# Three expert weight loads of a decoder trunk: sixteen partitions of each leave as two transfers of their own

## The chip, the cores and the metric

One core of a Trainium2 chip runs the whole kernel. The metric is the device time of one execution in microseconds (us). The kernel before took 1204.89 us in the median of 3 runs, from 1203.92 to 1206.35 us.

## What is computed

A decoder trunk of two layers on 256 tokens of width 1024, all in float32, and a last RMSNorm. Layer 0 has sliding-window attention and a dense SwiGLU; layer 1 has stick-breaking attention and a mixture of experts. Only the mixture of experts is touched here, cut to what matters:

```python
def swiglu(h, w_gate, w_up, w_down):
    return (jax.nn.silu(h @ w_gate) * (h @ w_up)) @ w_down

def moe_swiglu(h, router, w_gate, w_up, w_down):
    # top-2-of-8 routing: combine has two nonzero weights for each token
    ...
    for e in range(N_EXPERTS):
        out = out + combine[:, e:e + 1].astype(t.dtype) * swiglu(t, w_gate[e], w_up[e], w_down[e])
```

`w_gate` and `w_up` of an expert are 1024 x 3584, `w_down` is 3584 x 1024. The eight experts together are 352 MB of weights that come from HBM once.

## The kernel before

The last two thirds of the span are the mixture of experts. It goes through **items**, one for each expert, in an order that the router's counts give (`item_expert`). Even items are heavy (three chunks of 32 tokens, `CHUNKS`), odd ones light (two, `LIGHT`). An item needs 12 **loads** (`LOADS`): four of the gate weights, four of the up weights, four of the down weights. A load is 128 partitions by 7168 float32 values, 28,672 bytes to a partition and 3584 KB in all. A load has the number m from 0 to 11 in its item i, so (m, i) = (1, 2) is the second gate load of item 2.

The loads go round six buffers, `slots[0]` to `slots[5]` (`slot_of`); 12 loads to an item mean that load (1, i) is always in slot 1. All of them are issued by SyncE (SP) in `expert_loads` (lines 940 to 973), in the order in which TensorE (PE) uses them, and each issue waits until the load that had the slot before has been multiplied: `load_used` (line 763) waits on `loads_used`, or, for the last load of a gate, up or down group, on the bank that its last matmul fills. Loads 6 to 20 of the whole sequence (`HALVED`) go out as two halves of the columns; the three loads that the change touches, numbers 25, 37 and 49, are not among them. The last item's down loads go out in parts (`parted`).

A load that is neither halved nor parted is one transfer, and its landing adds 16 to the semaphore of its slot:

```python
load_used(sp, *load_before(m, i))
slot, arrived = slots[n], load_full[n]
sp.dma_start(slot[:, here:SLOT], src[:, here:SLOT]).then_inc(arrived, 16)
```

On PE, `load` (line 2452) waits for `load_full[n]` before the first matmul on a slot, `gate_or_up` (line 2470) runs the matmuls of the gate and up loads, and `expert_down` (line 2527) those of the down loads. All matmuls are recorded under line 1948, that of a helper.

Of the kernel before, what the change touches and what calls it, by code (L numbers as in the profile page):

```python
# [15 lines left out]
P = 128  # L16
SEQ, D = 256, 1024
TB = SEQ // P
DT = D // P
# [130 lines left out]
def load_end(m, i):  # L150

    kind = LOAD_ENDS[m]
    if kind == "y":
        return ("y", 1) if chunks(i) == CHUNKS else ("light y", 0)
    return kind, 2 * chunks(i) - 1
# [4 lines left out]
def slot_of(m, i):  # L160

    return FILL_ORDER[(min(i, E - 1) * LOADS + m if isinstance(i, int) else (E - 1) * LOADS + m) % SLOTS]
# [6 lines left out]
def parted(i):  # L169

    return not isinstance(i, int) or i >= E - 1
# [5 lines left out]
def halved(m, i):  # L177

    return isinstance(i, int) and i * LOADS + m in HALVED


def refilled_in_halves(m, i):

    return isinstance(i, int) and i * LOADS + m + SLOTS in HALVED


def load_before(m, i):

    if isinstance(i, int):
        i, m = divmod(i * LOADS + m - SLOTS, LOADS)  # L190
        return m, i
    if m >= SLOTS:
        return m - SLOTS, i
    return m + (LOADS - 1 - m) // SLOTS * SLOTS, i - 1


def landed(m, i, k):

    if k is None:
        return 16 * ((i * LOADS + m) // SLOTS + 1)  # L200
    uses = sum(slot_of(n, E - 1) == slot_of(m, E - 1) for n in range(LOADS))
    return k * (16 * uses) + 16 * (((E - 1) * LOADS + m) // SLOTS + 1 - uses)
# [263 lines left out]
def build(nc, a):  # L466

    ctx = ExitStack()
    with ctx:
# [3 lines left out]
        def sem(name):  # L473
            return ctx.enter_context(nc.semaphore(name))
# [179 lines left out]
        loads_used = sem("loads_used")  # L654
        half_full = [sem(f"half_full{n}") for n in range(SLOTS)]
        halves_used = sem("halves_used")
        scattered = sem("scattered")
        hidden_ready = sem("hidden_ready")
        x_in_banks = sem("x_in_banks")
# [81 lines left out]
        def full(eng, key, i=None):  # L741
            b, n, _ = USES[key]
            eng.wait_ge(psum_full[b], ahead_of(i, FILLS[b], LIGHT_FILLS[b]) + (n + 1 + moved(key, b, i) - none_back(b, i))
                        if looped(key) else n + 1)
            return bank[:, b, :]
# [18 lines left out]
        def load_used(eng, m, i):  # L764
            if m in LOAD_ENDS:
                full(eng, load_end(m, i), i)
            else:
                eng.wait_ge(loads_used, i * LOAD_COUNTED[-1] + LOAD_COUNTED[m])
# [91 lines left out]
        def _(sp):  # L860
# [66 lines left out]
            def slot_clear(n):  # L927

                if n in (1, 2):
                    full(sp, ("oT1", 0))  # L930
                    full(sp, ("oT1", FT // 2 - 1))
                    if n == 2:
                        used(sp, N_MOE - RAW + 1)
                elif n == 3:
                    used(sp, N_MOE - 2)
                elif n == 4:
                    used(sp, N_MOE - 1)
                elif n == 5:
                    full(sp, "quad logits")

            def expert_loads(e, i):
                for m in range(LOADS):
                    n = slot_of(m, i)
                    here = 0
                    if isinstance(i, int) and i * LOADS + m < SLOTS:
                        slot_clear(n)
                    elif halved(m, i):
                        sp.wait_ge(halves_used, i * LOADS + m - SLOTS + 1)
                        here = TILE
                    else:  # L950
                        load_used(sp, *load_before(m, i))
                    slot, arrived = slots[n], load_full[n]
                    if m < 2 * PAIRS:
                        kind, u = ("gate", "up")[m // PAIRS], m % PAIRS
                        src = a["moe_w_" + kind][0][bass.ds(e, 1), u * 2 * P:(u + 1) * 2 * P, :].rearrange(
                            "o (p r) f -> (o p) (r f)", r=2)
                        if here:
                            sp.dma_start(slot[:, 0:here], src[:, 0:here]).then_inc(half_full[n], 16)
                            load_used(sp, *load_before(m, i))
                        sp.dma_start(slot[:, here:SLOT], src[:, here:SLOT]).then_inc(arrived, 16)  # L960
                        continue
                    w = a["moe_w_down"][0][bass.ds(e, 1), :, :].rearrange("o (p r) d -> (o p) (r d)", p=P)
                    c0 = (m - 2 * PAIRS) * SLOT
                    if parted(i):
                        j = m - 2 * PAIRS
                        signals = [arrived] + [part_full[r] for r, (group, part) in LAST_PARTS.items() if group == j]
                        for first, last, signal in zip(LAST_CUTS[j], LAST_CUTS[j][1:], signals):
                            sp.dma_start(slot[:, first:last], w[:, c0 + first:c0 + last]).then_inc(signal, 16)
                        continue
                    if here:  # L970
                        sp.dma_start(slot[:, 0:here], w[:, c0:c0 + here]).then_inc(half_full[n], 16)
                        load_used(sp, *load_before(m, i))
                    sp.dma_start(slot[:, here:SLOT], w[:, c0 + here:c0 + SLOT]).then_inc(arrived, 16)

            def expert_of(n):

                return sp.value_load(item_expert[0:1, n], min_val=0, max_val=E - 1)

            expert_loads(0, 0)
            sp.wait_ge(order_ready, 1)  # L980
            for n in range(1, E):
                expert_loads(expert_of(slice(n, n + 1)), n)
# [3 lines left out]
            with sp.If(items > E):  # L986
                with sp.Fori(E, items, E) as before_pass:
                    with sp.Fori(0, E) as n:
                        expert_loads(expert_of(bass.ds(n, 1)), before_pass + n)
# [956 lines left out]
        def _(pe):  # L1946
# [505 lines left out]
            def load(m, i, k):  # L2452

                n = slot_of(m, i)
                if halved(m, i):
                    pe.wait_ge(half_full[n], 16 * ((i * LOADS + m) // SLOTS))
                pe.wait_ge(load_full[n], landed(m, i, k))
                return slots[n]

            def half_done(ins, m, i):  # L2460

                if refilled_in_halves(m, i):
                    ins.then_inc(halves_used, 1)
# [6 lines left out]
            def gate_or_up(kind, m0, i, k):  # L2470
# [14 lines left out]
                for u in range(joint):  # L2485
                    if kind == "u" and u == 1 and chunks(i) < CHUNKS:
                        results_back(i)
                    w = load(m0 + u, i, k)
                    for r in range(2):
                        for b in parts:  # L2490
                            ins = part(b, 2 * u + r, w[:, r * TILE:(r + 1) * TILE])
                        if r == 0:
                            half_done(ins, m0 + u, i)
                    load_done(ins, m0 + u)
                if joint < PAIRS:
                    w = load(m0 + joint, i, k)
                    for b in parts:
                        for r in range(2):
                            ins = part(b, 2 * joint + r, w[:, r * TILE:(r + 1) * TILE])
                            if r == 0 and b == parts[-1]:  # L2500
                                half_done(ins, m0 + joint, i)
                    load_done(ins, m0 + joint)
# [118 lines left out]
```

## Time and profile before

| what | value |
|---|---|
| median of 3 runs | 1204.89 us (1203.92 to 1206.35) |
| the profiled execution's own time | 1205.94 us |
| its span, first to last instruction | 1204.1 us |
| PE busy | 1181.5 us (98%) |
| DMA packets | 419.27 MB, mean 348 GB/s |
| of these, SyncE's hardware queue | 417.17 MB, 64080 packets |
| mean granted TensorE clock | 0.995 of full speed |

The span starts at 0 with the first instruction. The first expert load is issued at 338.74 us. A busy PE in these views means that matmuls were in its pipeline, not that it ran at its peak; the DMA share is the mean over 16 DMA engines.

### The profile page before, as it was taken

The numbers are of one execution on the slowest core, as the hardware profiler recorded it, in microseconds if no ns is written. First come the engines' busy times: TensorE is split into PE (matmuls) and PEld (weight loads), VectorE is DVE, ScalarE is ACT, GpSimd is POOL, SyncE is SP. The second block draws the span as 40 slices with busy tenths as digits, with TensorE's granted clock in tenths as the row PEclk, the third lists the DMA queues.
The fourth block names the chain that finished last, engine by engine and source line by source line (L and its number), as shares of the span: only waits on it lengthen the run. The fifth ranks groups of instructions, "written<-read, shape, count | busy, mean of one in ns | idle before, by whom it ended". The sixth has DMA issues, their size and how long they took to land.

```text
span 1204.1 us, 20636 instructions
## 1 busy us (share of the span) xinstructions
PE 1181.5 (98%) x9328; PEld 616.9 (51%) x9328; DVE 388.4 (32%) x679; ACT 246.7 (20%) x363; POOL 18.2 (2%) x28
## 2 busy tenths in 40 slices
PE   9999999999999999999999999999999989999996
PEld 7878888889877433343333333433423333333332
DVE  6977666667775402012001201200210200021131
ACT  6675434354554010000010000001001000101101
POOL 3000000000010000000000000000000000000000
PEclk9999999999999999999999999999999999999999
DMA  9445665475548999999999999999999999999995
GB/s 320 154 140 175 194 193 185 130 244 175 178 173 350 424 425 410 403 418 434 427 434 428 428 434 427 430 431 428 430 430 430 429 429 433 427 430 430 429 421 221
DMA packets 64648, 419.27 MB, mean 348 GB/s; under 512 B 3222, under 2 KB 37376, under 8 KB 49840
## 3 DMA queue, kind: packets, MB, share of 16 engines
q1 hardware_dynamic: 64080, 417.17, 85.1%
q8 instruction: 74, 1.21, 0.4%
q10 hardware_dynamic: 272, 0.57, 0.2%
q0 software_dynamic: 208, 0.20, 0.1%
q14 instruction: 14, 0.11, 0.0%
HBM read 416.86 MB, written 1.06 MB: 347 GB/s over the span
## 4 chain that ended last, share of the span: by engine, by line
PE 84%; DMA 8%; DVE 3%; issue 2%; ACT 1%; POOL 1%; SPq 0%; POOLq 0%; DVEq 0%
PE bank L1948 84%; DMA slot<-in_moe_w_gate 4%; DMA slot<-in_moe_w_down 3%; DVE free_later L1533 1%; ACT free_later L1173 1%; DMA free_later<-bias_dram 1%; DMA bias_dram<-free_later 0%; DMA x<-in_x 0%; DVE low_area L804 0%; POOL split_area L1045 0%; PE bank L1991 0%; DVE misc L1543 0%; DVE free_later L835 0%; POOL free_later L1027 0%; PE bank L2187 0%
## 5 line engine op out<-in xcount | busy, mean ns | idle before, releaser
L1948 PE MATMUL bank<-slot,swa_area 128*32 128x448 f32 x5120 | 486.4, 540 | 3.9 <-DMA slot<-in_moe_w_gate 2.5
L1948 PEld LDWEIGHTS bank<-slot,swa_area 128*32 128x32 f32 x5120 | 174.7, 109 | 307.7 <-issue 304.3
L1948 PE MATMUL bank<-split_area 128*128 128x512 f32 (+1 forms) x1104 | 314.7, 360 | 1.1 <-DVE split_area L1432 0.8
L1948 PE MATMUL bank<-slot,misc 128*64 128x512 f32 (+2 forms) x1360 | 258.0, 598 | 6.3 <-DMA slot<-in_moe_w_down 6.3
L1948 PEld LDWEIGHTS bank<-split_area 128*128 128x128 f32 x1104 | 192.8, 189 | 31.9 <-issue 4.1
L1948 PEld LDWEIGHTS bank<-slot,misc 128*64 128x64 f32 (+1 forms) x1360 | 74.1, 128 | 184.2 <-issue 174.2
L1948 PE MATMUL bank<-split_area,low_area 128*128 128x256 f32 x544 | 144.4, 280 | 0.0
L804 DVE TENSOR_TENSOR low_area<-raw_area,split_area 128x2048 fp32r<-128x2048 f32 (+1 forms) x56 | 122.9, 2198 | 47.0 <-ACT split_area L782 47.0
L782 ACT CAST split_area<-raw_area 128x2048 fp32r<-128x2048 f32 (+1 forms) x59 | 107.8, 1835 | 72.5 <-PE bank L1948 69.8
L1948 PEld LDWEIGHTS bank<-split_area,low_area 128*128 128x128 f32 x544 | 103.0, 189 | 4.1
L1832 DVE COPY next_slots<-bank 96x3 f32<-96x3 f32 x8 | 1.2, 156 | 318.9 <-PE bank L1948 318.9
L1842 DVE SCALAR_TENSOR_TENSOR misc<-bank,slot_sum,misc 128x448 f32<-128x448 f32 x40 | 26.7, 667 | 164.2 <-issue 103.8
L1948 PE MATMUL bank<-low_area,split_area 128*128 128x512 f32 (+1 forms) x200 | 76.1, 381 | 0.0
L1313 ACT COPY after_slots<-bank 128x512 f32<-128x512 f32 x8 | 4.7, 586 | 319.8 <-PE bank L1948 319.8
L1307 ACT ACTIVATE misc<-bank 128x448 f32<-128x448 f32 x40 | 21.8, 544 | 224.9 <-PE bank L1948 224.9
L1299 ACT COPY swa_area<-bank 128x256 f32<-128x256 f32 (+1 forms) x14 | 5.9, 418 | 211.4 <-PE bank L1948 211.3
L1818 DVE TENSOR_TENSOR x<-x,bank 128x512 f32<-128x512 f32 x28 | 17.4, 681 | 88.2 <-PE bank L1948 88.2
L1948 PEld LDWEIGHTS bank<-low_area,split_area 128*128 128x128 f32 x200 | 37.6, 188 | 6.5
L1948 PEld LDWEIGHTS bank<-swa_area,qT 128*128 128x128 f32 (+2 forms) x384 | 31.8, 173 | 7.5 <-issue 6.4
L1948 PE MATMUL bank<-swa_area,qT 128*128 128x96 f32 (+5 forms) x384 | 34.1, 273 | 0.1
L1604 DVE TENSOR_REDUCE free_later<-bank 128x256 f32<-128x512 f32 x48 | 31.9, 684 | 1.2
L1805 DVE TENSOR_SCALAR slot_token<-slot_sum 128x4 f32<-128x4 f32 x8 | 1.3, 166 | 88.0 <-PE bank L1948 88.0
(196 smaller groups left out, 483.2 us busy)
## 6 DMA issues: line engine op xcount, KB each, us to landing
slot<-in_moe_w_gate SPq DMA_DIRECT2D x28, 3584.0 KB, 33.0
slot<-in_moe_w_up SPq DMA_DIRECT2D x26, 3584.0 KB, 31.4
slot<-in_moe_w_down SPq DMA_DIRECT2D x23, 3584.0 KB, 36.6
slot<-in_moe_w_down SPq DMA_DIRECT2D x16, 1792.0 KB, 13.3
slot<-in_moe_w_up SPq DMA_DIRECT2D x12, 1792.0 KB, 10.9
slot<-in_moe_w_gate SPq DMA_DIRECT2D x8, 1792.0 KB, 9.9
raw_area<-in_sb_w_qkv SPq DMA_DIRECT2D x12, 1024.0 KB, 5.2
raw_area<-in_ffn_w_down SPq DMA_DIRECT2D x11, 1024.0 KB, 4.8
```

Source lines behind the costliest of these rows:

```text
L782: nc.scalar.copy(high[n % SPLIT][:, :, 0:c], raw[r][:, :, 0:c]).then_inc(high_done, 1)
L804: nc.vector.tensor_tensor(low[n % RAW][:, :, 0:c], raw[n % RAW][:, :, 0:c], high[n % SPLIT][:, :, 0:c].bitcast(F32), ALU.subtract).then_in ...
L1173: ins = nc.scalar.activation(s[:, n, c0:c1], s[:, n, c0:c1], ACT.Exp, bias=shift[:, m, tb, n:n + 1], accum_out=row_sum[:, m, tb, n:n + 1])
L1299: freed(nc.scalar.copy(gathered[part][:, :, 0:cap], p[:, 0:HALF_T * cap].rearrange("p (t s) -> p t s", t=HALF_T)), ("gather", part))
L1307: freed(nc.scalar.activation(swiglu_part(b), from_bank(p), ACT.Silu), ("g", b))
L1313: freed(nc.scalar.copy(y_joint, p), y_of(i))
L1533: freed(V.tensor_tensor(s[:, 2 * half:2 * half + 2, c0:c1], b[:, 0:2 * n].rearrange("p (j k) -> p j k", j=2), bias_mask[:, first:first + 3 ...
L1604: ins = V.tensor_reduce(out[:, s * SEQ:(s + 1) * SEQ], p.rearrange("p (a s) -> p s a", a=2), axis=AX.X, op=ALU.add)
L1805: link(V.tensor_scalar(slot_token[:, :], slot_sum[:, :, 2], -float(SEQ), float(SEQ), ALU.mult, ALU.add))
L1818: freed(V.tensor_tensor(part, part, p, ALU.add), (back_of(i), tb * DH + dh))
L1842: freed(V.scalar_tensor_tensor(hidden_part, from_bank(p), weight, hidden_part, ALU.mult, ALU.mult), ("u", b))
L1948: return nc.tensor.matmul(out, lhsT, rhs, start=start, stop=stop, **kw)
```

## The change

The loads (1, 2), (1, 3) and (1, 4) are no longer one transfer of 128 partitions but three: partitions 112, 114, ... 126, then partitions 113, 115, ... 127 (8 partitions each), then partitions 0 to 111. The two transfers of 8 add to a semaphore of their own, `rows_full`, the one of 112 adds to the slot's. PE waits for both before its first matmul on the slot.

```diff
+ROWED = ((1, 2), (1, 3), (1, 4))
+ROWED_AT = P - DT * 2
+ROW_SETS = 2
+
+def rowed(m, i):
+    return isinstance(i, int) and (m, i) in ROWED
...
+        rows_full = sem("rows_full")
...
+                        if rowed(m, i):
+                            for k in range(ROW_SETS):
+                                sp.dma_start(slot[ROWED_AT + k::ROW_SETS, :], src[ROWED_AT + k::ROW_SETS, :]).then_inc(rows_full, 16)
+                            sp.dma_start(slot[0:ROWED_AT, :], src[0:ROWED_AT, :]).then_inc(arrived, 16)
+                            continue
                         sp.dma_start(slot[:, here:SLOT], src[:, here:SLOT]).then_inc(arrived, 16)
                         continue
...
                 if halved(m, i):
                     pe.wait_ge(half_full[n], 16 * ((i * LOADS + m) // SLOTS))
+                if rowed(m, i):
+                    pe.wait_ge(rows_full, 16 * ROW_SETS * (ROWED.index((m, i)) + 1))
                 pe.wait_ge(load_full[n], landed(m, i, k))
```

On SP, at the start of item 2, before (the `ISA` rows are register instructions that carry the waits; `psum_full3` is the bank that the last up load of item 1 fills):

```order
L960 ISA [waits loads_used]
L960 DMA slot0<-in_moe_w_gate 128x7168
L960 ISA [waits psum_full3]
L960 DMA slot1<-in_moe_w_gate 128x7168
L960 ISA [waits loads_used]
L960 DMA slot2<-in_moe_w_gate 128x7168
```

and in the changed kernel:

```order
L976 ISA [waits loads_used]
L976 DMA slot0<-in_moe_w_gate 128x7168
L973 ISA [waits psum_full3]
L973 DMA slot1<-in_moe_w_gate 8x7168
L973 ISA
L973 DMA slot1<-in_moe_w_gate 8x7168
L974 ISA
L974 DMA slot1<-in_moe_w_gate 112x7168
L976 ISA [waits loads_used]
L976 DMA slot2<-in_moe_w_gate 128x7168
```

The wait ahead of slot 1 is the same, and it now stands before three transfers in place of one; items 3 and 4 read alike.

On PE, at the first matmuls of that load, in the changed kernel:

```order
L1964 MATMUL bank<-slot0,swa_area 32x448 x27
L1964 MATMUL bank<-slot1,swa_area 32x448 [waits load_full1,rows_full]
L1964 MATMUL bank<-slot1,swa_area 32x448 x47
L1964 MATMUL bank<-slot2,swa_area 32x448 [waits load_full2]
L1964 MATMUL bank<-slot2,swa_area 32x448 x47
L1964 MATMUL bank<-slot3,swa_area 32x448 [waits load_full3]
```

The second row waited for `load_full1` alone before; nothing else moved on PE, and nothing at all on the other engines.

## Rows read from the trace of the kernel before

**Rows 1.** The chain of waits that ended last, in order of time: start, us, what.

```profile
951.26 42.55 DMA slot<-in_moe_w_gate
...
994.05 118.15 PE bank L1948 x1040
...
1143.95 40.37 DMA slot<-in_moe_w_down
```

**Rows 2.** Waits of PE from 480 us on: us in total, times, longest.

```profile
PE bank L1948 <- DMA slot<-in_moe_w_down: 6.3, 6, 2.4
PE bank L1948 <- DMA slot<-in_moe_w_gate: 2.5, 1, 2.5
...
PE bank L1948 <- DMA slot<-in_moe_w_up: 0.2, 1, 0.2
```

**Rows 3.** Timeline of PE: start, us, what, [idle before <- releaser].

```profile
951.29 6.22 PE L1948 MATMUL bank<-slot,swa_area 128*32 128x448 f32 x64 [0.25 <-DMA slot<-in_moe_w_up]
959.89 7.90 PE L1948 MATMUL bank<-slot,misc 128*64 128x512 f32 x28 [2.38 <-DMA slot<-in_moe_w_down]
...
985.34 6.23 PE L1948 MATMUL bank<-slot,misc 128*64 128x512 f32 x28 [1.64 <-DMA slot<-in_moe_w_down]
994.05 37.94 PE L1948 MATMUL bank<-slot,swa_area 128*32 128x448 f32 x384 [2.48 <-DMA slot<-in_moe_w_gate]
```

**Rows 4.** Windows: length, busy us of PE, PEld, DVE, ACT, POOL, PEclk, DMA share, GB/s.

```profile
591.00:650.00 59.00, 59.00 (x637) 21.00 (x636) 2.39 (x15) 3.85 (x7) 0.00 (x0) 1.00 1.00 429
...
905.00:951.00 46.00, 46.00 (x480) 15.87 (x470) 4.87 (x19) 2.76 (x5) 0.00 (x0) 1.00 1.01 431
951.00:994.00 43.00, 36.31 (x212) 13.99 (x208) 6.37 (x15) 1.54 (x3) 0.00 (x0) 0.96 1.01 430
```

**Rows 5.** Single gate loads issued at 564, 664, 761, 951 us: KB, us to landing.

```profile
slot<-in_moe_w_gate SPq DMA_DIRECT2D x1, 3584.0 KB, 25.3
slot<-in_moe_w_gate SPq DMA_DIRECT2D x1, 3584.0 KB, 28.4
slot<-in_moe_w_gate SPq DMA_DIRECT2D x1, 3584.0 KB, 35.9
slot<-in_moe_w_gate SPq DMA_DIRECT2D x1, 3584.0 KB, 42.6
```

**Rows 6.** Waits of SP's issues, 557 to 1131 us: us in total, times, longest.

```profile
SPq L960 <- PE bank L1948: 382.8, 48, 14.2
```

**Rows 7.** Windows of 2 us at the end of the loads, columns as in rows 4.

```profile
1182.00:1184.00 2.00, 1.79 (x8) 0.36 (x4) 0.00 (x0) 0.00 (x0) 0.00 (x0) 1.00 0.70 292
1184.00:1186.00 2.00, 1.63 (x8) 0.63 (x10) 0.00 (x0) 0.00 (x0) 0.00 (x0) 1.00 0.56 233
1186.00:1188.00 2.00, 2.00 (x12) 0.84 (x10) 0.00 (x0) 0.00 (x0) 0.00 (x0) 1.00 0.48 199
1188.00:1190.00 2.00, 2.00 (x12) 0.74 (x8) 0.00 (x0) 0.00 (x0) 0.00 (x0) 1.00 0.51 209
1190.00:1192.00 2.00, 2.00 (x12) 1.20 (x10) 0.00 (x0) 0.00 (x0) 0.00 (x0) 1.00 0.39 160
1192.00:1194.00 2.00, 2.00 (x10) 0.36 (x6) 0.00 (x0) 0.00 (x0) 0.00 (x0) 1.00 0.06 23
```

**Rows 8.** The same windows around the landing of the first expert load.

```profile
350.00:352.00 2.00, 1.84 (x9) 1.23 (x8) 1.34 (x2) 1.97 (x5) 0.00 (x0) 1.00 0.47 201
352.00:354.00 2.00, 1.92 (x14) 1.70 (x15) 1.73 (x4) 1.73 (x1) 0.83 (x1) 1.00 0.00 0
```

**Rows 9.** DMA queues of the page: packets, MB, share of 16 engines' span.

```profile
q8 instruction: 74, 1.21, 0.4%
```

**Rows 10.** DMA issues of the whole span: count, KB each, median us to landing.

```profile
x<-in_x SPq DMA_DIRECT2D x2, 512.0 KB, 4.1
...
result<-qT SPq DMA_DIRECT2D x4, 256.0 KB, 2.1
```

**Rows 11.** SP's issue instructions for gate loads, 655 to 900 us: ns min/median/max.

```profile
L960 SPq DMA_DIRECT2D slot<-in_moe_w_gate x12: 332/333/338, 655.5 to 884.2; - x12
```

## The prediction

> **What bounds the kernel now.** I began with the chain of waits, because PE is busy nearly throughout and that alone says little. Two transfers stand in it: a gate load issued at 951.26 us that takes 42.55 us, and a part of the last down weights at 1143.95 us with 40.37 us; between them PE runs 118.15 us [rows 1]. So DMA ends the wait at two places. PE's waits from 480 us on say how much: 6.3 + 2.5 + 0.2 = 9.0 us [rows 2]. The timeline puts 0.25 + 2.38 + 1.64 + 2.48 = 6.75 us of them into item 5, at 951 to 994 us [rows 3]; the other 2.25 us lie in the last item's parts.
>
> Next, whether DMA is late there or had been falling behind. Its share is 1.00 or 1.01 at 429 to 431 GB/s from item 2 to item 5, while PE was without a gap until 951 us [rows 4]. Gate loads issued at 564, 664, 761 and 951 us land after 25.3, 28.4, 35.9 and 42.6 us [rows 5]: the backlog grows. SP meanwhile sits waiting for PE to free slots, 382.8 us in 48 waits [rows 6]. So the queue is never empty from item 2 on, and DMA time lost or won at a touched load is not given back before 994 us; it arrives in item 5's waits, then, as PE starts later or earlier, in the last item's. The kernel's end follows the slowest DMA engine microsecond for microsecond, for a gain only while the 6.75 us of waits last.
>
> Last, how even the 16 engines are. At the end of the loads the share falls to 0.70, then stays at 0.56, 0.48, 0.51 and 0.39 with 233 to 160 GB/s, until 0.06 in the window to 1194 us [rows 7]. About half the engines are done by 1184 us, the other half work 8 to 10 us longer, and do not speed up when left alone (half the share, half the 430 GB/s). The shares times 2 us add to 5.4 us, so evenly spread work would end at 1187.4 us. At the first expert load nothing of this shows: 0.47, then 0.00 [rows 8]. The lag is gathered on the way. Other traffic that fits are 74 instruction packets, 0.4% of 16 engines' span [rows 9]: 4.8 us for each engine, 9.6 us if only half of them carry it.
>
> **The change part by part.** *Price of a row.* A load is 3,670,016 bytes; at 430 GB/s it takes 8.53 us. Each of 16 engines then has 8 of the 128 partitions' rows, 1.07 us a row.
>
> *SP.* Two more issues at three loads, 0.33 us each [rows 11], 2.0 us in all: hidden by SP's waits for PE [rows 6]. Without that cover they would still hide behind a backlog of 25 us and more [rows 5]. Zero.
>
> *PE.* Three matmuls wait for one more semaphore. The rows go out ahead of the 112 partitions, so the wait for these should end last; PE did not wait at those places before [rows 4]. Behind the waiting matmul stands the rest of the gate load, so if the rows were late, all of PE would be. Zero.
>
> *The 112 partitions.* If they spread over 16 engines, each has 7 rows: one row, 1.07 us, less on every engine. If the split does not come out even, nothing is saved. So -1.07 to 0 us a load.
>
> *The two transfers of 8.* No row shows a transfer to a few partitions of a slot; all were 128 wide. Bounds for one: nothing, if engines with time to spare carry it; 1.07 us, one row at the usual pace; 2.1 us, the landing of a 256 KB store, nearest in size to 224 KB; 4.1 us, that of a 512 KB load [rows 10]. Only eight engines can be given a whole row, so the question is which eight, and whether they hold up the others. I take 2.1 us, the nearest row, and let the late engines feel it: sixteen neighbouring partitions that engines of the late half also write take a second stream, and the early half's work gets in their way. By the Trainium skill, "SBUF — State Buffer", section "Door 1: The DMA port swizzle", partitions 112 to 127 lie behind 4 of 16 ports, each of some 27 GB/s; as an estimate, one transfer of eight rows through them takes 2.1 us. No row here shows such a port.
>
> *Sum.* The late engines pay 2 x 2.1 - 1.07 = 3.1 us a load, 9.4 us for three. The profiled execution took 1205.94 us, 1.05 us above the median of the runs shown, so the forecast is 1204.89 + 9.4 = **1214.3 us**. Cheap end: -1.07 x 3 = -3.2 us. Dear end: 4.1 us a transfer and nothing saved, 8.2 x 3 = 24.6 us, 1229.5 us.
>
> **The rivals.** *A, it evens the engines: faster.* The eight engines that take the rows are the early half and take them at 1.07 us. They get 9 rows a load, the late half 7; three loads bring the halves 6.4 us closer, less than their distance of 8 to 10 us, and the late half sets the end 3.2 us sooner: 1201.7 us. For it: exactly half the engines lag, and 6.75 us of waits are there to win. Against: no row says which half. Even at 2.1 us a transfer the early half would lose only 3.1 x 3 = 9.4 us and just use up its lead, so what decides is the late half: A holds while a transfer of eight rows delays it by less than 0.53 us, half of the row it is spared. By the Trainium skill, "DMA: Bandwidth & Descriptors", section "Why a DMA increments its semaphore by 16 and not by 1", eight partitions go on the eight lowest-numbered engines. The rows show lag without numbers, so this settles neither A nor B.
>
> *B, the rows fall on the late half:* 9 rows in place of 8, 3 x 1.07 = 3.2 us later, 1208.1 us. For and against: the same missing row.
>
> *D, it washes out.* The rows keep back what the 112 partitions save, or the halves are mixed among the eight and a late engine outside them still sets the end: within 1.5 us of 1204.9 us. That the change does not act at all is ruled out by the order of SP's transfers.
>
> **How the numbers follow.** A measurement of this kernel tells some 0.2% from no change, 2.4 us. Chances: the forecast 0.40 (slower throughout), A 0.32, B 0.12, D 0.16. A's 3.2 us are little above 2.4 us; I give 0.30 of its 0.32 to faster and 0.02 to the same. Faster 0.30; same 0.02 + 0.16 = 0.18; slower 0.40 + 0.12 = 0.52. The range starts at A's 1201.7 us less the 1.0 us by which the lowest run lies under the median, 1200.7 us, and ends at the dear end, 1230 us. Pile-ups beyond that (0.10) and gains beyond A (0.07) are left out. Forecast and B alone would span 1207 to 1230 us.
>
> **What would show it.** If the forecast holds, DMA moves under 430 GB/s in windows of 30 us around 580, 690 and 790 us; loads issued behind the touched ones land later than 25 to 36 us; item 5's waits grow from 6.75 us to about 16 us; the PE clock and the matmuls stay as they are. If A holds, GB/s stays, item 5's waits shrink to about 3.5 us and the plateau of half share at the end gets 6 us shorter. If B holds, that plateau grows by 6 us. A wait of PE at the first matmul of a touched load would show the zero for PE wrong. The forecast is wrong if the late half is not held up by the rows at all, or if the pile-up does not end with the load that causes it.

## The result and the profile after

The change makes the kernel slower: 1257.43 us in the median of 6 runs (1250.63 to 1259.27) against 1204.89 us (1203.92 to 1206.35), a ratio of 1.0427 with a 95% interval of 1.0402 to 1.0453. The profiled execution is the lowest of the six, 1250.63 us with a span of 1248.9 us, so the views below show 44.8 us of the 52.5.

These windows can be set beside [rows 4]. The columns are as there; the last two are the DMA share and GB/s.

```profile
560.00:591.00 31.00, 31.00 (x186) 12.54 (x180) 5.84 (x15) 0.96 (x2) 0.00 (x0) 1.00 1.02 324
591.00:620.00 29.00, 29.00 (x306) 9.61 (x306) 0.00 (x0) 0.58 (x1) 0.00 (x0) 1.00 0.99 370
620.00:650.00 30.00, 30.00 (x336) 11.26 (x332) 2.39 (x15) 3.26 (x6) 0.00 (x0) 1.00 1.01 430
...
680.00:710.00 30.00, 30.00 (x186) 8.30 (x186) 4.24 (x15) 1.17 (x2) 0.00 (x0) 1.00 1.02 284
710.00:740.00 30.00, 22.43 (x208) 6.83 (x200) 0.00 (x0) 0.00 (x0) 0.00 (x0) 0.89 0.99 376
...
800.00:830.00 30.00, 17.70 (x100) 5.42 (x100) 0.00 (x0) 0.58 (x1) 0.00 (x0) 0.77 1.03 252
830.00:860.00 30.00, 22.25 (x224) 7.60 (x220) 0.00 (x0) 0.00 (x0) 0.00 (x0) 0.89 0.98 352
```

Read the last two columns together. At each of the three loads the engines are busy all the time, 0.98 to 1.03, but what they move falls from 430 to as little as 252 GB/s, and between the loads it is 430 again. What is missing to 430 GB/s comes to 11.7 us of DMA time at item 2, 14.0 us at item 3 and 17.9 us at item 4 (for item 2, (430-324) x 31 / 430 + (430-370) x 29 / 430), 43.6 us together, of the span's 44.8: nearly all of the lost time is DMA pace at the touched loads.

PE's waits for loads from 480 us on, as in [rows 2], are 44.3 us in place of 9.0:

```profile
PE bank L1964 <- DMA slot<-in_moe_w_gate: 26.8, 6, 10.7
PE bank L1964 <- DMA slot<-in_moe_w_down: 12.8, 9, 2.4
PE bank L1964 <- DMA slot<-in_moe_w_up: 4.7, 3, 2.3
```

and PE's timeline, as in [rows 3], shows that they begin two items earlier than before:

```profile
718.72 7.87 PE L1964 MATMUL bank<-slot,swa_area 128*32 128x448 f32 x64 [4.16 <-DMA slot<-in_moe_w_gate]
...
821.90 12.18 PE L1964 MATMUL bank<-slot,swa_area 128*32 128x448 f32 x96 [10.70 <-DMA slot<-in_moe_w_gate]
841.84 28.80 PE L1964 MATMUL bank<-slot,swa_area 128*32 128x448 f32 x288 [7.75 <-DMA slot<-in_moe_w_gate]
...
1031.77 7.92 PE L1964 MATMUL bank<-slot,misc 128*64 128x512 f32 x28 [2.19 <-DMA slot<-in_moe_w_down]
1040.48 36.29 PE L1964 MATMUL bank<-slot,swa_area 128*32 128x448 f32 x384 [0.79 <-DMA slot<-in_moe_w_gate]
```

The load of item 2 is hidden, as PE is ahead there; item 3's touched load ends a wait of 4.16 us, and at item 4 PE waits 10.70 us for the load before the touched one and 7.75 us for the touched one itself. The 96 matmuls between these two take 12.18 us, where before a load of a heavy item took 9.5 us ([rows 3]: 384 matmuls, four loads, in 37.94 us). Windows around them say why:

```profile
810.00:822.00 12.00, 1.30 (x10) 0.27 (x10) 0.00 (x0) 0.58 (x1) 0.00 (x0) 0.68 1.04 215
822.00:834.00 12.00, 12.00 (x96) 3.70 (x96) 0.00 (x0) 0.00 (x0) 0.00 (x0) 0.75 1.00 207
```

With PE at work for 1.30 of 12 us, its granted clock is 0.68 of full speed, a mix of its two levels of 1.2 and 2.4 GHz, and still 0.75 while it works again. Over the span PE is busy 1191.2 us in place of 1181.5 us. Its 35.3 us of new waits and these 9.7 us are 45.0 us, close to the span's 44.8. This is the same time as the 43.6 us above, seen from PE, and the two are not to be added.

Where the chain of waits meets the first two loads of item 4, it has names that it had not before:

```profile
811.21 10.45 another core or an unknown queue
821.66 0.25 issue
821.90 12.18 PE bank L1964 x96
834.08 7.62 another core or an unknown queue
```

No other core runs. PE's timeline above gives the two waits to gate loads, and the trace agrees: the load before the touched one was issued at 768.9 us and landed at 821.7 us, the touched one's 112 partitions at 779.1 and 841.7 us. That is 52.8 and 62.6 us, more than any wait that the chain puts down to a load, 44.4 us at most. The 112 partitions come last, as the prediction had it: the last landing on `rows_full` in item 4 is at 826.0 us. Each transfer of 8 has nine landings in the trace and the 112 have sixteen, as a whole load has; the rows of the DMA issues give a time to landing only for the latter:

```profile
slot<-in_moe_w_gate SPq DMA_DIRECT2D x3, 3136.0 KB, 52.2
...
slot<-in_moe_w_gate SPq DMA_DIRECT2D x6, 224.0 KB
```

### The profile page after: what moved, and what is told of

Same layout as the page of the kernel before. It is cut to its first block, busy times and chain, and to the rows that moved or that the text cites. A ratio compares the mean times of both kernels' runs of the same rounds, so it can differ in the third digit from the quotient of the medians.

```text
span 1248.9 us, 20657 instructions
## 1 busy us (share of the span) xinstructions
PE 1191.2 (95%) x9328; PEld 621.7 (50%) x9328; DVE 388.3 (31%) x679; ACT 246.6 (20%) x363; POOL 18.1 (1%) x28
## 4 chain that ended last, share of the span: by engine, by line
PE 79%; DMA 14%; issue 2%; another core or an unknown queue 1%; ACT 1%; DVE 1%; POOL 0%; SPq 0%; POOLq 0%; DVEq 0%
PE bank L1964 78%; DMA slot<-in_moe_w_down 7%; DMA slot<-in_moe_w_up 4%; DMA slot<-in_moe_w_gate 3%; ACT free_later L1189 1%; DMA raw_area<-in_swa_w_qkv 0%; PE bank L2203 0%; POOL split_area L1061 0%; PE bank L2007 0%; DVE low_area L815 0%; DVE qT L1945 0%; PE bank L2412 0%; DVE split_area L1448 0%; DVE free_later L1549 0%
## 5 line engine op out<-in xcount | busy, mean ns | idle before, releaser
L1964 PE MATMUL bank<-slot,swa_area 128*32 128x448 f32 x5120 | 493.4, 545 | 32.7 <-DMA slot<-in_moe_w_gate 26.8
L1964 PEld LDWEIGHTS bank<-slot,swa_area 128*32 128x32 f32 x5120 | 177.8, 110 | 340.4 <-issue 326.3
L1964 PE MATMUL bank<-slot,misc 128*64 128x512 f32 (+2 forms) x1360 | 260.1, 601 | 12.8 <-DMA slot<-in_moe_w_down 12.8
```

Source lines behind the costliest of these rows:

```text
L1964: return nc.tensor.matmul(out, lhsT, rhs, start=start, stop=stop, **kw)
```

## The experiments

There are three theories of where the DMA pace goes. **Shared paths:** a group of partitions is written through one path that is no faster than one engine; in a whole load of 128 partitions each engine has a path for itself, in other transfers two or more engines meet at one and share its pace. **Small transfers:** transfers of 8 partitions are slow in themselves. **Uneven split:** 112 partitions are not shared out evenly. The kernels differ from the changed one in the three loads alone, and in PE's wait for them; each was timed beside the kernel before, which took 1204.4 to 1205.3 us. Where partitions are not named in the table, they are left out, and the output lacks them. The diffs show only the lines that tell the runs apart.

| run | what is sent for each of the three loads | us | ratio, 95% interval |
|---|---|---|---|
| e1_only112 | 0 to 111 | 1231.4 | 1.0224 (1.0193 to 1.0256) |
| e2_neighbours | 112 to 119, 120 to 127, 0 to 111 | 1258.5 | 1.0435 (1.0377 to 1.0493) |
| e3_halves64 | 64 to 127, 0 to 63 | 1248.3 | 1.0354 (1.0332 to 1.0376) |
| e4_one16 | 112 to 127, 0 to 111 | 1247.5 | 1.0349 (1.0328 to 1.0371) |
| e5_only32to95 | 32 to 95 | 1194.6 | 0.9913 (0.9896 to 0.9930) |
| e6_only0to63 | 0 to 63 | 1217.8 | 1.0102 (1.0085 to 1.0119) |
| e7_own | 0 to 31 in four by every fourth, 32 to 95 | 1203.6 | 0.9993 (0.9983 to 1.0002) |
| e8_crowded | 0 to 31 in four of neighbours, 32 to 95 | 1226.7 | 1.0187 (1.0170 to 1.0204) |
| e9_no_clash | 0 to 31 and 96 to 127 in eight by every fourth, 32 to 95 | 1240.9 | 1.0307 (1.0280 to 1.0333) |
| e10_item2 | the change, at item 2 alone | 1216.3 | 1.0099 (1.0082 to 1.0116) |
| e11_rows | the change's two of 8, 32 to 95 | 1215.1 | 1.0084 (1.0067 to 1.0101) |
| e12_own2 | two of 8 by every fourth of 0 to 31, 32 to 95 | 1197.9 | 0.9945 (0.9925 to 0.9964) |
| e13_others_paths | 96 to 127 in four by every fourth, 32 to 95 | 1227.8 | 1.0199 (1.0182 to 1.0216) |

The runs below 1.0 send less of the weights; none that sends all of them is faster than the kernel before.

### The parts of the change: e1, e2, e3, e4

```diff
 e1_only112
-                            for k in range(ROW_SETS):
-                                sp.dma_start(slot[ROWED_AT + k::ROW_SETS, :], src[ROWED_AT + k::ROW_SETS, :]).then_inc(rows_full, 16)
-                if rowed(m, i):
-                    pe.wait_ge(rows_full, 16 * ROW_SETS * (ROWED.index((m, i)) + 1))
 e2_neighbours
+                                at = slice(ROWED_AT + k * DT, ROWED_AT + (k + 1) * DT)
+                                sp.dma_start(slot[at, :], src[at, :]).then_inc(rows_full, 16)
 e3_halves64
-ROWED_AT = P - DT * 2
-ROW_SETS = 2
+ROWED_AT = P // 2
+ROW_SETS = 1
 e4_one16
-ROW_SETS = 2
+ROW_SETS = 1
```

> The 112-partition transfer alone: the sixteen rows 112 to 127 of the three loads are left out, so the output lacks them. Shared paths (neighbouring partitions are written through one path, no faster than one engine's pace): the 112 rows meet few clashes of their own, -1 to +2 us a load, 1202 to 1211 us. Small transfers (the two transfers of 8 are slow in themselves): they are gone, -1.07 us a load, 1201.7 us. Uneven split (112 rows do not split evenly over the engines, which is where the change loses its 50 us): most of the loss stays, 1240 us or more.

Measured 1231.4 us: half of the loss is there without any small transfer, and with an eighth less to move. That is beyond what I gave shared paths, less than I gave the uneven split, and small transfers fail as the whole cause. The trace says more. All sixteen landings are there for each of the three loads, and a DMA packet, which is one row of 28,672 bytes, takes longer: of the 782 that start from 565 to 625 us, 159 take over 1.15 us, up to 2.7 us. In the kernel before these are 4 of 897, and the usual packet takes 1.07 us. So rows are held up, which an uneven split by itself would not do. The window from 580 to 600 us, columns as above:

```profile
580.00:600.00 20.00, 20.00 (x144) 6.52 (x144) 0.00 (x0) 0.58 (x1) 0.00 (x0) 1.00 0.96 293
```

> The two transfers of 8 take partitions 112 to 119 and 120 to 127 in place of every second one; the rest is the changed kernel. Shared paths: eight engines now meet on half as many paths in each transfer, so each takes longer and the time rises above the change's 1257 us, to 1270 to 1300 us. Small transfers and uneven split: nothing depends on which partitions the eight are, 1257 us.

Measured 1258.5 us (1250.2 to 1265.4), as the change. By this run alone shared paths had missed. It stays unexplained why neighbours cost nothing more here, since they do in e8, and since single packets do take longer here at the first touched load, up to 4.7 us against the change's 3.5.

> Each of the three loads as two transfers of 64 partitions, 64 to 127 first, then 0 to 63; no small transfer, 4 rows for each of 16 engines in each. Shared paths, if each half of the partitions has its own: sixteen engines at half of the paths go at half the pace, one more load's time of 8.5 us for each of the three, about 1230 us. Small transfers: 1205 us. Uneven split: 1205 us, as 64 splits evenly.

Measured 1248.3 us: 43 us for two transfers that by their count of rows split evenly and are far from small. The uneven split falls as the sole cause, and so do small transfers; shared paths has the side right, and its 25.6 us are too few. The same window, now at less than half of 430 GB/s with busy engines:

```profile
580.00:600.00 20.00, 20.00 (x144) 6.46 (x144) 0.00 (x0) 0.58 (x1) 0.00 (x0) 1.00 0.96 204
```

> The sixteen rows 112 to 127 as one transfer over 16 engines, then the 112. Shared paths: sixteen engines at the same few paths, the loss is like the change's, 1240 to 1270 us. Small transfers: half as many of them, 1225 to 1235 us, and no uneven load of the engines. Uneven split of the 112: as the change, 1257 us.

Measured 1247.5 us, within what shared paths gave, above what small transfers gave, and below the uneven split's 1257 us.

### Same shape, other partitions: e5 and e6

```diff
-                            for k in range(ROW_SETS):
-                                sp.dma_start(slot[ROWED_AT + k::ROW_SETS, :], src[ROWED_AT + k::ROW_SETS, :]).then_inc(rows_full, 16)
-                            sp.dma_start(slot[0:ROWED_AT, :], src[0:ROWED_AT, :]).then_inc(arrived, 16)
+                            sp.dma_start(slot[32:96, :], src[32:96, :]).then_inc(arrived, 16)
```

and `0:64` for `32:96` in e6; PE's wait on `rows_full` goes in both.

> Of the three loads only partitions 32 to 95 are sent, as one transfer of 64; the other 64 partitions are left out, so the output lacks them. Shared paths, with the 64 partitions in groups of four and every engine taking four neighbouring rows: no two engines meet, the transfer takes half a load's time, 4.3 us less for each of the three, 12.8 us less for DMA, of which PE's waits of 9.0 us can give back some 5 to 9 us: 1196 to 1200 us, and 430 GB/s throughout. By the Trainium skill, SBUF - State Buffer, section Door 1: The DMA port swizzle, these 64 partitions lie behind all sixteen ports. Rival, any shape but 128 partitions is slow in itself: GB/s falls at the three loads and the time is that of the run with partitions 0 to 63 alone.

> Of the three loads only partitions 0 to 63 are sent, as one transfer of 64; the other 64 are left out. Same bytes and shape as the run with 32 to 95. Shared paths: two engines meet at each of half as many paths, the 64 rows take a whole load's time or more and hold up the loads before and behind, 1205 to 1230 us, with GB/s down to some 220 at the three loads. By the Trainium skill, SBUF - State Buffer, section Door 1: The DMA port swizzle, these 64 partitions lie behind eight of sixteen ports. Rival, the shape alone counts: the same time as with partitions 32 to 95.

Measured 1194.6 us, 1.4 us below what I gave shared paths, and 1217.8 us, as I gave. The two transfers have the same bytes and the same number of partitions; only which partitions they are differs, and that is 23.2 us. First e5, then e6, in the window of the first touched load:

```profile
580.00:600.00 20.00, 20.00 (x142) 6.50 (x142) 0.00 (x0) 0.58 (x1) 0.00 (x0) 1.00 1.00 429
```

```profile
580.00:600.00 20.00, 20.00 (x142) 6.51 (x142) 0.00 (x0) 0.59 (x1) 0.00 (x0) 1.00 0.96 319
```

429 GB/s against 319, where I had expected some 220, with busy engines in both. This is what shared paths says and no theory of shapes can. e5 did not hold 430 GB/s throughout, as I had expected it to: from 680 to 720 us it moved 375 and 388 GB/s, at shares of 0.90 and 0.94, with 43 of 968 row packets over 1.15 us from 660 to 730 us; why is open. Its 12.8 us less DMA time bring 10.2 us: PE's waits for loads from 480 us on fall from 9.0 to 1.7 us, and PE is busy for 1178.0 us in place of 1181.5.

### Transfers of 8 with nobody to meet: e7, e8, e11, e12

```diff
 e7_own (four transfers) and e12_own2 (two)
+                                at = slice(k, QUAD, 4)
 e8_crowded
+                                at = slice(k * DT, (k + 1) * DT)
 e11_rows
+                                at = slice(ROWED_AT + k, P, ROW_SETS)
 all four
+                                sp.dma_start(slot[at, :], src[at, :]).then_inc(rows_full, 16)
+                            sp.dma_start(slot[32:96, :], src[32:96, :]).then_inc(arrived, 16)
```

> Partitions 0 to 31 of the three loads as four transfers of 8, each with every fourth partition, then 32 to 95 as one of 64; partitions 96 to 127 are left out. Eight engines have 8 rows, as in a whole load, the others 4. Shared paths: the eight partitions of a transfer lie in eight groups, nobody meets, so at most 1205 us; 1196 to 1200 us if the eight engines are the early half, about 1205 us if they are the late half. Small transfers (they are slow in themselves): twelve of them cost more than the change's six, above 1230 us.

> As the run before it (partitions 96 to 127 left out), but each of the four transfers of 8 takes eight neighbouring partitions. Shared paths: four engines meet at each of two paths, a transfer takes four rows' time in place of one, 12.8 us more a load on those engines and hold-ups for others, 1220 to 1270 us. Small transfers: the same as with every fourth partition.

Measured 1203.6 and 1226.7 us. Twelve small transfers bring the time back to the kernel before where their eight partitions are four apart, and cost 23 us more where they are neighbours. The two kernels read the same rows of the weights. Small transfers fall for good. In the window from 580 to 600 us e7 stands at the full pace, e8 does not:

```profile
580.00:600.00 20.00, 20.00 (x142) 6.51 (x142) 0.00 (x0) 0.59 (x1) 0.00 (x0) 1.00 1.01 432
```

```profile
580.00:600.00 20.00, 20.00 (x144) 6.50 (x144) 0.00 (x0) 0.59 (x1) 0.00 (x0) 1.00 0.96 304
```

e7 also answers the question on which my rivals A and B hung. Its eight engines have 8 rows, the others 4, and it takes as long as the kernel before; e5, with 4 rows for all, takes 9 us less. The small transfers lose no pace themselves (432 GB/s, and 4 of 898 row packets over 1.15 us), so the slowest engines are among the eight.

> The change's own two transfers of 8 (every second one of 112 to 127), then 32 to 95 as one of 64; partitions 0 to 31 and 96 to 111 are left out. Eight engines have 6 rows, the others 4. Shared paths: two engines at each of four paths, and a third that has them in the loads around; the two transfers cost 4.3 us in place of 2.1, which leaves the eight at a whole load's time, 1203 us, to 1215 us where the third is held up. Small transfers: two a load as in the change, so about half its loss or more stays, above 1225 us.

> As the run before it, with the same counts of rows for every engine, but the two transfers of 8 take every fourth one of partitions 0 to 31; 2, 3, 6, 7 and so on to 31 and 96 to 127 are left out. Shared paths: nobody meets; engines with 6 rows save 2 a load, 6.4 us in all, some 1198 us, between the 1194.6 us of no rows and the 1203.6 us of four. Small transfers: as the run before it.

Measured 1215.1 and 1197.9 us. These have the change's six small transfers at the change's place and at a place where nobody meets, with the same rows for every engine: 17.2 us for the place. e12 lies where two rows a load put it, between e5 and e7. The window shows e11 first:

```profile
580.00:600.00 20.00, 20.00 (x142) 6.50 (x142) 0.00 (x0) 0.58 (x1) 0.00 (x0) 1.00 0.94 349
```

and then e12:

```profile
580.00:600.00 20.00, 20.00 (x140) 6.43 (x140) 0.00 (x0) 0.59 (x1) 0.00 (x0) 1.00 1.01 431
```

### One load alone: e10

```diff
-ROWED = ((1, 2), (1, 3), (1, 4))
+ROWED = ((1, 2),)
```

> The change at item 2 alone, where PE did not wait before. If DMA time lost there is never given back, a third or a little less of the change's 50 us, as the windows at its first load say some 12 us: 1215 to 1222 us, with the waits in item 5. If PE's lead at item 2 hides it: 1205 us.

Measured 1216.3 us, 11.9 us more than before, and the changed kernel's windows lack 11.7 us at item 2. PE does not wait at item 2 here either; the lost time turns up as waits in items 3 and 5, where I had expected item 5 alone. The first and the last of PE's waits on loads from 560 to 1010 us, of ten:

```profile
755.31 6.22 PE L1964 MATMUL bank<-slot,swa_area 128*32 128x448 f32 x64 [1.09 <-DMA slot<-in_moe_w_up]
...
1005.33 5.09 PE L1964 MATMUL bank<-slot,swa_area 128*32 128x448 f32 x52 [0.79 <-DMA slot<-in_moe_w_gate]
```

### Meetings between transfers: e9 and e13

```diff
 e9_no_clash (ROW_SETS = 8)
+                                at = slice(k // 4 * 3 * QUAD + k % 4, k // 4 * 3 * QUAD + QUAD, 4)
 e13_others_paths (ROW_SETS = 4)
+                                at = slice(3 * QUAD + k, P, 4)
```

> All 128 partitions are sent: 0 to 31 and 96 to 127 as eight transfers of 8 with every fourth partition, then 32 to 95 as one of 64. Within a transfer nobody meets; eight engines have 12 rows, the others 4. Shared paths, with the slowest engines among the eight: 4 rows more a load for them, 4.3 us, 12.8 us for three, some 1218 us, and up to 1230 us where the rows 96 to 127 meet the engines that have these partitions in whole loads. Rival A carried further, the eight are the early half: the late half has 4 rows less, 1196 to 1205 us. Small transfers: 24 of them, four times the change's, far above 1257 us.

Measured 1240.9 us, above the 1230 us to which I let shared paths go. Small transfers, at four times the change's number, would have been far worse than the change; it is 16.5 us better.

> Partitions 96 to 127 of the three loads as four transfers of 8 with every fourth one, then 32 to 95 as one of 64; 0 to 31 are left out. The same counts and the same steps as the run with 0 to 31 that took 1203.6 us, so nobody meets within a transfer, but the eight engines now write where the other eight write in whole loads. If such meetings across transfers cost, both sides go at half the pace for 4 rows: 4.3 us a load, up to 12.8 us, 1208 to 1217 us, which is what the run with all 128 partitions lay above its 1218 us. If only meetings within one transfer count: 1204 us.

Measured 1227.8 us against e7's 1203.6 us. By shared paths nobody meets within a transfer in either, and in e13 the eight engines write on the paths that the other eight use in the whole loads before and behind. That costs 24.2 us, twice what I gave it at most. The window again:

```profile
580.00:600.00 20.00, 20.00 (x142) 6.51 (x142) 0.00 (x0) 0.59 (x1) 0.00 (x0) 1.00 0.97 334
```

## Why the prediction was wrong

The side was right, and so was the idea that the small transfers would be slow where their rows land. But half of the loss came from a transfer that the forecast took for a saving. The size was off: 9.4 us forecast, 24.6 us at the dear end, and 52.5 us measured. By its steps:

- **What bounds the kernel** held: DMA time lost at a touched load is not given back. e10 loses 11.9 us for 11.7 us of missing DMA time. That it would come in item 5's waits did not hold: the loss was larger than PE's lead, so waits began at item 3, and item 5 has 7.2 us of them after 6.75.
- **SP, zero:** held, though its issues are dearer than the 0.33 us of [rows 11]; the two of 8 at item 2 took 0.66 and 0.84 us.
- **PE, zero:** missed. At items 3 and 4 the touched load itself ended a wait, 4.16 and 7.75 us.
- **The 112 partitions, -1.07 to 0 us a load: the step that failed.** I counted rows for each engine and not where they land. e1 has this transfer alone and loses 26.1 us, 8.7 us a load, though it sends less; its row packets are held up, to about twice their usual time and more.
- **The two transfers of 8, 2.1 us each, 3.1 us a load with the row that is spared:** the mechanism was the one that I named, the size too small. On top of the 112 they cost another 26.0 us, 8.7 us a load. In a place where nobody meets they cost no more than their rows (e12), so the runs leave nothing of it to the transfers' size. I had bounded the price by a 512 KB load's landing of 4.1 us [rows 10], a row of 128 partitions, as a whole load has; such a row can't bound a meeting that a whole load does not have.
- **Rivals.** A needed the eight engines to be the early half. They hold the slowest ones (e7 against e5), so without any meeting the change would have come out near B's or D's time, not at A's. Nine rows for these engines would be at most B's 3.2 us of the loss; no run has them by themselves.
- **The clock** was to stay as it is; it fell after the new waits, and PE worked 9.7 us longer for the same matmuls.

By the Trainium skill, "SBUF — State Buffer", section "Door 1: The DMA port swizzle", a partition's port follows from bits 2 to 4 and 6 of its number, four neighbours to a port, and the one 32 above shares it. The runs agree: 32 to 95, which reach all ports by that rule, move at 429 GB/s and 0 to 63, which reach half of them, at 319 GB/s in the same window (e5, e6); eight partitions four apart keep the full pace, and eight neighbours cost 23 us more (e7, e8). For one transfer of 8 the rule gave an estimate of 2.1 us. The error was mine: I applied the rule to the small transfers and not to the 112 partitions, nor to the loads around.

What stays open: why neighbours cost nothing more than every second partition next to the 112 (e2), and why meetings across transfers cost about twice the shared pace (e13, e9). One held-up row might delay rows behind it that meet nobody; that is argued and not tried. In every run a row also keeps its partition, so what is read changes with where it lands. That reading costs the time would have to explain both e5 against e6, the same number of rows 32 further on, and e7 against e8, the same rows in another grouping; no run sends the same rows to other partitions. And which engine writes which partitions of a transfer is inferred from these times, as the trace's packets carry no engine.

## What to carry to other kernels

Here a whole load ran at the full pace, and a cut across partitions broke that, for the transfer that is cut and for those around it; cut along the columns, as this kernel does with its halves and parts, or keep to partitions that a run has shown at full pace, as 32 to 95 or every fourth one of 0 to 31 here. Before giving work to the engines that are ahead, find out which these are: a plateau of half the share at the end does not say so. Do not take a DMA share of 1.00 for pace; read it beside GB/s.

## What the runs showed of the hardware

- Engines that are held up count as busy: 1.02 to 1.03 at 252 to 324 GB/s, 1.01 at 430.
- The hold-up shows in single packets. A row's packet takes 1.07 us, and a held-up one often about 2 us, up to 3.5 us in the change. From 565 to 625 us, packets over 1.15 us are 159 of 782 in e1, 102 of 805 in e6, 88 of 781 in e8 and 68 of 818 in e11, but 4 of 897 in e5, 4 of 898 in e7 and 3 of 899 in e12.
- The late engines are not one half in order. In e7 the sixteen landings of one load split in two groups of eight, which fits the rows that they were spared. Below are three loads, by the time of their issue, and the sixteen landings in us after the first:

```
570.5: 0.0 0.4 1.2 1.5 1.6 1.7 1.7 1.9  4.0 4.2 4.4 4.4 4.5 4.6 5.3 5.3
767.2: 0.0 0.2 0.2 0.3 1.5 1.6 1.6 1.7  5.8 5.9 6.1 6.3 6.8 7.1 10.1 10.1
884.6: 0.0 0.2 1.7 1.7 3.0 3.1 3.1 3.2  5.8 5.9 6.1 6.3 6.8 7.0 11.7 11.7
```

  Between the last two, most of the first group, which was spared four rows a load, fell back by some 1.5 us, and of the second group only two did. Lag comes in such steps, on most of one group and on two engines of the other, and these two end last. The 74 instruction packets of [rows 9] may be these steps; that is a guess, as no run took them away.
- After a wait of 10.70 us PE's clock was granted at 0.68 and 0.75 of full speed, and a load's 96 matmuls took 12.18 us.
